# Key projection: where the norm's factors are multiplied in, in how many pieces the weights are split, and which engine does the low parts

**Profiler page.** The page is one execution under the profiler, slowest core; times in us unless marked ns, Lnnn a source line. Parts: engine busy times, 40 slices in busy tenths (PEclk is TensorE's granted clock), DMA queues, the critical chain, the costliest instruction groups (busy, mean ns, idle before and its releaser), DMA issues. The chain is left out here.

```text
span 785.5 us, 13108 instructions; the slowest of 8 cores (771.1 to 785.5 us)
## 1 busy us (share of the span) xinstructions
PE 720.0 (92%) x4849; PEld 679.7 (87%) x4849; DVE 513.8 (65%) x995; ACT 460.7 (59%) x838; POOL 125.7 (16%) x234
## 2 busy tenths in 40 slices
PE   4899999999689989786899999997899999999995
PEld 4798999999579879544799899997899999999995
DVE  3656888778769976745768733685657666554542
ACT  5634656698665799782446465765546565544440
POOL 1342222123217656200000000000000000000000
PEclk9899999999869999888989999998899999999997
DMA  8994576344376764471921200001845555665511
GB/s 252 301 314 128 181 231 190 100 149 137 88 217 143 186 155 111 125 199 32 278 55 29 54 1 28 3 1 52 275 164 164 178 170 181 172 183 165 184 55 57
DMA packets 47902, 111.63 MB, mean 142 GB/s; under 512 B 10432, under 2 KB 25088, under 8 KB 47200
## 3 DMA queue, kind: packets, MB, share of 16 engines
q1 hardware_dynamic: 45472, 103.03, 45.6%
q0 software_dynamic: 2368, 7.79, 2.7%
HBM read 96.26 MB, written 13.42 MB: 140 GB/s over the span
## 5 line engine op out<-in xcount | busy, mean ns | idle before, releaser
L627 PE MATMUL vacc<-vw_hi,vhi 128*128 128x352 f32 (+1 forms) x272 | 88.5, 325 | 0.0
L627 PE MATMUL vacc<-vw_lo,vhi 128*128 128x352 f32 (+1 forms) x272 | 87.5, 322 | 0.0
L627 PE MATMUL vacc<-vw_hi,vlo 128*128 128x352 f32 (+1 forms) x272 | 87.5, 322 | 0.0
L2152 DVE TENSOR_TENSOR fw_lo<-fw_raw,fw_hi 128x1024 fp32r<-128x1024 f32 x42 | 51.4, 1224 | 36.7 <-ACT fw_hi L2108 36.7
L1142 PE MATMUL kacc<-kx_hi,kw_hi 128*128 128x416 f32 x160 | 60.2, 377 | 15.6 <-DVE kw_lo L1200 10.5
L2036 PE MATMUL facc<-fa_hi,fw_hi 128*128 128x272 f32 x256 | 74.4, 290 | 0.0
L2036 PE MATMUL facc<-fU_hi,fw_hi 128*128 128x272 f32 x256 | 74.2, 290 | 0.0
L2036 PE MATMUL facc<-fa_hi,fw_lo 128*128 128x272 f32 x256 | 74.1, 289 | 0.0
L2036 PE MATMUL facc<-fU_hi,fw_lo 128*128 128x272 f32 x256 | 74.1, 289 | 0.0
L2036 PE MATMUL facc<-fU_lo,fw_hi 128*128 128x272 f32 x256 | 73.7, 288 | 0.0
L2036 PE MATMUL facc<-fa_lo,fw_hi 128*128 128x272 f32 x256 | 73.7, 288 | 0.0
(11 more groups left out here) (290 smaller groups left out, 1938.9 us busy)
## 6 DMA issues: line engine op xcount, KB each, us to landing
fw_raw<-w_blocks SPq DMA_DIRECT2D x42, 512.0 KB, 3.7
S_all<-w_blocks SPq DMA_DIRECT2D x30, 512.0 KB, 3.6
DTn<-x_groups SPq DMA_DIRECT2D x40, 208.0 KB, 4.1
vraw<-x_tiles SPq DMA_DIRECT2D x16, 512.0 KB, 4.3
vx_row<-x SPq DMA_DIRECT2D x16, 512.0 KB, 5.2
values<-vz POOLq DMA_DIRECT2D x16, 352.0 KB, 3.6
keys<-late SPq DMA_DIRECT2D x20, 208.0 KB, 2.7
pV<-values SPq DMA_DIRECT2D x4, 1024.0 KB, 14.8
```

Source lines behind the costliest of these rows:

```text
L627: mm = pe.matmul(acc[u % 3][0:rows, 0:HALF_Z], xs[i % 2][:, c, 0:rows], ws[:, c, cols], start=(c == 0 and j == 0), stop=(c == DC - 1 and j ...
L2152: dve.tensor_tensor(w_lo[s % WR][:, :, :], w_raw[s % RAW], w_hi[s % WR][:, :, :].bitcast(F32), ALU.subtract).then_inc(s_wlo, 1)
```

**Timings so far.**

| what | value |
|---|---|
| time, median of 3 runs (lowest, highest) | 785.5 us (783.2, 786.57) |
| the profiled execution's own time; span of its slowest core | 787.29 us; 785.5 us |
| busy share of the span: PE, DVE, ACT, POOL | 92%, 65%, 59%, 16% |
| key stage, first matmul to the start of the last (core 3) | 213.9 to 322.0 us |
| PE's matmul records in the stage | 480, weight load every 0.187 us at the full clock |
| VectorE busy from 265 to 275 us; PE | 9.72 of 10.00 us; 9.45 us |
| ScalarE busy from 285 to 300 us; PE | 14.61 of 15.00 us; 12.91 us |
| 128x1024 split elsewhere in the kernel: ACT high part, DVE low part | 1.05 us, 1.22 us |
| weights' low parts on DVE in this stage | 32 of 128x128, 11.1 us in all |

**Task.**

```
def _rmsnorm(x, g):
    y = x32 * lax.rsqrt(jnp.mean(x32 * x32, axis=-1, keepdims=True) + EPS)
    return (y * g.astype(jnp.float32)).astype(x.dtype)

z = _rmsnorm(h, g) @ w_in          # one projection, its columns cut into
qa, ka, va, qi, ki, wi, qb, kb, vb = jnp.split(z, cuts, axis=-1)
...
logits = jnp.einsum('bqhcd,blhcd->bhcql', qb, kb)   # differential attention uses kb
```

**Change tried.** The factors multiply the tokens (ScalarE's high part with a scale, VectorE's low part as a fused multiply and subtract) in place of the weights. The weights are split without a factor, block 0 in two halves and blocks 1 to 3 whole: five pieces in place of 32. VectorE makes the low parts of all tokens; GpSimd makes the low parts of both halves of the keys up to the last steps. All eight chunks of the first group are loaded ahead of weight blocks 2 and 3.

```diff
--- before.py
+++ after.py
...
     GROUPS = ROWS // TG
     STEPS = GROUPS * KBLK
     XR, RAW = 14, 5
-    POOL_STEPS = STEPS - 1
+    POOL_STEPS = (STEPS - 2, STEPS - 1)
     with ExitStack() as ctx:
         ph = Phase(nc, ctx, "k")
         sb, ps, sem = ph.sb, ph.ps, ph.sem
...
         w_rest = OT[:, :, :].rearrange("p c t -> p (c t)")[:, 0:(KBLK - W_EARLY) * DC * P]\
             .rearrange("p (b c f) -> p b c f", b=KBLK - W_EARLY, c=DC)
 
-        def w_raw(b, c):
-            return w_late[:, b, c, :] if b < W_EARLY else w_rest[:, b - W_EARLY, c, :]
+        def w_raw(b):
+            return w_late[:, b] if b < W_EARLY else w_rest[:, b - W_EARLY]
+
+        w_parts = [(0, slice(0, DC // 2)), (0, slice(DC // 2, DC))] + [(b, slice(0, DC)) for b in range(1, KBLK)]
+
+        def w_split(b, c):
+
+            return 1 + [i for i, (block_b, part) in enumerate(w_parts) if block_b == b and part.start <= c < part.stop][0]
         x_raw = [DTn[:, i * TG:(i + 1) * TG] for i in range(RAW)]
         x_hi = [sb(f"x_hi{i}", [P, TG], F32R) for i in range(XR)]
         x_lo = [sb(f"x_lo{i}", [P, TG], F32R) for i in range(XR)]
...
                 sp.dma_start(RB[g % 2], rinv.rearrange("n p -> (n p)")[key_group(g)].partition_broadcast(P))\
                     .then_inc(s_rb[g % 2], 16)
 
-            for i in range(X_EARLY, RAW):
+            for i in range(X_EARLY, DC):
                 load_x(i)
             for b in range(W_EARLY, KBLK):
                 sp.dma_start(w_rest[:, b - W_EARLY], w_keys[:, b]).then_inc(s_w[b - W_EARLY], 16)
-                if b == W_EARLY:
-                    for i in range(RAW, DC):
-                        load_x(i)
             for i in next_chunks(0):
                 load_x(i)
             sp.dma_start(DTf[:, :], dist_late).then_inc(s_dt, 16)
-            sp.wait_ge(s_wlo, W_EARLY * DC)
+            sp.wait_ge(s_wlo, w_split(W_EARLY - 1, DC - 1))
             load_rb(0)
             load_rb(1)
 
...
                     load_x(i)
                 if s == KBLK:
                     sp.wait_ge(s_q0, 1)
-                    sp.wait_ge(s_wlo, KBLK * DC)
+                    sp.wait_ge(s_wlo, w_split(KBLK - 1, DC - 1))
                 for dst, src in preloads[2 * (s - KBLK):2 * (s - KBLK) + 2] if s >= KBLK else ():
                     sp.dma_start(dst, src).then_inc(s_pre, 16)
                 if b == 0 and 1 <= g < GROUPS - 1:
...
 
         @block.gpsimd
         def _(pool):
-            def split_x(i):
-                pool.wait_ge(s_xhi, i + 1)
-                pool.wait_ge(s_xlo, i)
-                pool.tensor_tensor(x_lo[i % XR][:, :], x_raw[i % RAW], x_hi[i % XR][:, :].bitcast(F32),
-                                   ALU.subtract).then_inc(s_xlo, 1)
             pool.memset(QBs, 0.0).then_inc(s_q0, 1)
             pool.wait_ge(s_q0, 1)
-            for s in range(POOL_STEPS + 1):
-                for i in next_chunks(s):
-                    split_x(i)
-
-                if 0 < s <= POOL_STEPS:
-                    if next_chunks(s):
-                        pool.wait_ge(s_xlo, next_chunks(s)[-1] + 1)
-                    key_low(pool, s - 1, 1, s_klo[1])
-                    pool.wait_ge(s_klo[1], s)
+            for s in range(STEPS):
+                for u in range(2):
+                    if s < POOL_STEPS[u]:
+                        key_low(pool, s, u, s_klo[u])
+                        pool.wait_ge(s_klo[u], s + 1)
 
         @block.tensor
         def _(pe):
...
                     if b == 0:
                         pe.wait_ge(s_xlo, i + 1)
                     if g == 0:
-                        pe.wait_ge(s_wlo, s * DC + c + 1)
+                        pe.wait_ge(s_wlo, w_split(b, c))
                     for j, (ws, xs) in enumerate(((w_hi, x_hi), (w_hi, x_lo), (w_lo, x_hi))):
                         mm = pe.matmul(acc[s % 4][:, 0:TG], ws[:, b, c, :], xs[i % XR][:, :],
                                        start=(c == 0 and j == 0), stop=(c == DC - 1 and j == 2))
...
 
         @block.scalar
         def _(act):
-            def split_w(b, c):
+            def split_w(i):
+                b, part = w_parts[i]
                 if b >= W_EARLY:
                     act.wait_ge(s_w[b - W_EARLY], 16)
-                act.activation(w_hi[:, b, c, :], w_raw(b, c), ACT.Copy, scale=gain_sb[:, c:c + 1]).then_inc(s_whi, 1)
+                act.activation(w_hi[:, b, part, :], w_raw(b)[:, part, :], ACT.Copy).then_inc(s_whi, 1)
 
             def split_x(i):
                 if i >= X_EARLY:
...
                         act.wait_ge(s_mm, g * KBLK + KBLK)
                     else:
                         act.wait_ge(s_xfree, g * (DC - 1) + c + 1)
-                act.activation(x_hi[i % XR][:, :], x_raw[i % RAW], ACT.Copy).then_inc(s_xhi, 1)
+                act.activation(x_hi[i % XR][:, :], x_raw[i % RAW], ACT.Copy,
+                               scale=gain_sb[:, i % DC:i % DC + 1]).then_inc(s_xhi, 1)
 
             def key_high(s):
                 g, b = divmod(s, KBLK)
...
                     act.activation(K[part, 2 * b + u, cols], KF[s % 3][part, :], ACT.Copy).then_inc(s_khi, 1)
 
             for c in range(DC):
+                if c % (DC // 2) == 0:
+                    split_w(c // (DC // 2))
                 split_x(c)
-                split_w(0, c)
-            for b in range(1, KBLK):
-                if b == KBLK - 1:
-                    for i in next_chunks(0):
-                        split_x(i)
-                for c in range(DC):
-                    split_w(b, c)
+            for i in range(2, len(w_parts)):
+                split_w(i)
             for s in range(STEPS):
-                for i in next_chunks(s) if s > 0 else ():
+                for i in next_chunks(s):
                     split_x(i)
                 if s > 0:
                     key_high(s - 1)
...
 
         @block.vector
         def _(dve):
-            def split_w(b, c):
-                dve.wait_ge(s_whi, b * DC + c + 1)
-                dve.scalar_tensor_tensor(w_lo[:, b, c, :], w_raw(b, c), gain_sb[:, c:c + 1],
-                                         w_hi[:, b, c, :].bitcast(F32), ALU.mult, ALU.subtract).then_inc(s_wlo, 1)
+            def split_w(i):
+                b, part = w_parts[i]
+                dve.wait_ge(s_whi, i + 1)
+                dve.tensor_tensor(w_lo[:, b, part, :], w_raw(b)[:, part, :], w_hi[:, b, part, :].bitcast(F32),
+                                  ALU.subtract).then_inc(s_wlo, 1)
 
             def split_x(i):
                 dve.wait_ge(s_xhi, i + 1)
-                dve.wait_ge(s_xlo, i)
-                dve.tensor_tensor(x_lo[i % XR][:, :], x_raw[i % RAW], x_hi[i % XR][:, :].bitcast(F32),
-                                  ALU.subtract).then_inc(s_xlo, 1)
+                dve.scalar_tensor_tensor(x_lo[i % XR][:, :], x_raw[i % RAW], gain_sb[:, i % DC:i % DC + 1],
+                                         x_hi[i % XR][:, :].bitcast(F32), ALU.mult, ALU.subtract).then_inc(s_xlo, 1)
 
             def take(s):
                 g, b = divmod(s, KBLK)
...
                     .then_inc(s_kf, 1)
 
             def low_parts(s):
-                key_low(dve, s, 0, s_klo[0])
-                if s >= POOL_STEPS:
-                    dve.wait_ge(s_klo[1], s)
-                    key_low(dve, s, 1, s_klo[1])
+                for u in range(2):
+                    if s >= POOL_STEPS[u]:
+                        dve.wait_ge(s_klo[u], s)
+                        key_low(dve, s, u, s_klo[u])
 
             for c in range(DC):
+                if c % (DC // 2) == 0:
+                    split_w(c // (DC // 2))
                 split_x(c)
-                split_w(0, c)
-            for b in range(1, KBLK):
-                for c in range(DC):
-                    split_w(b, c)
-            dve.wait_ge(s_wlo, W_EARLY * DC)
+            for i in range(2, len(w_parts)):
+                split_w(i)
+            dve.wait_ge(s_wlo, w_split(W_EARLY - 1, DC - 1))
             for s in range(STEPS):
+                for i in next_chunks(s):
+                    split_x(i)
                 take(s)
                 if s == 0:
                     choice.bound_scores(dve, far)
```

**After the run.** New time over old: 1.0097, so slower.

The changed kernel took 796.85 us (median of 20 runs, lowest 787.23), the kernel before 785.07 us (20 runs). The ratio is 1.0097 (95% interval 1.0067 to 1.0127): slower. The profiled execution took 787.42 us.

A forecast was written before the change was run, and what follows sets the result against it. TensorE was taken to set the key stage's pace but wait at its start and middle: 4 us gained at the start, about 3 in the middle, 2 given back, so 5 us off, to 780.5 us, range 774 to 787.

The forecast's parts named there:

- 2 given back: Steady part of the key stage: 2 us lost where VectorE is full, its work there growing by 4 us.
- The gain at the start: Start of the key stage: with tokens loaded first, the first step ends some 4 us earlier.
- the eighth: Eighth token chunk at the key stage's start: lands near 220.7 us, chunks going on at 1.2 us each.
- The weights' low parts: Start of the key stage: five weight pieces save VectorE about 6 us of its 11.1.
- VectorE's first take: Start of the key stage: held until 234.78 us before, it comes about 5 us earlier.
- The middle: Middle of the key stage: about 3 us gained of TensorE's 6.8 us wait for GpSimd's token low parts.
- the danger: Key stage on VectorE: token low parts stand behind halvings of over 2 us, so are sometimes still late.
- VectorE's extra work: Steady part of the key stage: VectorE gets 4 us more work, and starts it 5 us sooner.
- The other side: Key stage: VectorE stalls at token low parts, TensorE waits for result buffers, half a microsecond a step, 791 us; slower: 0.13.
- VectorE's price per low part: Key stage: 32 token low parts of 1158 ns on GpSimd take VectorE about 0.6 us each, 19 us in all.

**Why the prediction was wrong.**

The forecast was 780.5 us, faster: 4 us gained at the start of the stage, 3 in its middle, and 2 given back. The kernel became slower by a ratio of 1.0097 (1.0067 to 1.0127), and in a second timing by 1.0057 (1.0030 to 1.0083).

**Main cause: VectorE makes the second group's token low parts too late.** While the first token group is multiplied, VectorE also runs the search's passes of 2.3 to 2.7 us. The low parts now stand behind these and the takes (a take is VectorE's reading of a step's result): the last one was done 34.3 us into the stage instead of 31.1, while TensorE was ready for that group 2.9 us earlier than before. The group's first step, the fifth of the stage, took 12.8 us instead of 5.8, and the stage 110.7 instead of 106.9. Changing the engines' roles alone in the kernel before gave a stage of 111.6 us and 788.86 us against 785.03. Cutting those passes from 2064 to 64 scores in the first group, in the changed kernel, brought the step to 4.5 us and the stage to 102.7. All of the change but the roles, without the factors, had a stage of 104.9. Whether another order of the same work on VectorE would do was not tried.

**The gain at the start: right in kind, 2.5 us instead of 4.** The first step fell from 12.1 to 9.6 us. The forecast let tokens go on landing every 1.2 us. They did not come so evenly, but the eighth, on which the end of the step hangs, came when it said: ScalarE began to round it 6.7 us after the first matmul (median of the cores), and the forecast's 220.7 us is 6.8 after that of the core it was read on. The size was wrong because it was read from the sixth tile, 4.1 us sooner by the forecast; the eighth had begun at 9.0 before, so 2.3 us was there to gain, and the step ended some 3 us behind it in both kernels. The weights' low parts did get cheaper as forecast, 5.1 us in five pieces (2.5, 1.4 and 1.2) against 11.1, and were done 7.0 us sooner. But VectorE's first take, forecast about 5 us sooner, came only 2.8 sooner (17.2 us after the first matmul against 20.0): three token low parts now stand ahead of it, and then it waited for the norms, 2.50 us on core 7.

**The middle: the step that failed.** The forecast counted 3 us as gained of the 6.8 for which TensorE waited for GpSimd's token low parts, and 2 as given back where VectorE is full. It named the danger, low parts standing behind halvings (passes of the search) of over 2 us, but took its price from VectorE's extra work, 4 us over the steady part of the stage. The gain came in part: by medians of the cores, the first step of the third group fell from 5.9 to 4.5 us and that of the fourth from 8.2 to 7.3, while that of the fifth group rose from 4.5 to 5.8. The price was far too small: the first step of the second group alone rose by 7.0 us. The 6.8 had come from one core, which did not wait in that step before; the other seven waited 0.4 to 2.6 us for GpSimd there. What mattered was the order of VectorE's work from its first take on. Up to the fifth step it was busy 7.28 of 7.40 us (236.8 to 244.2 us, core 7), and between 247 and 257 us 9.8 of 10, while TensorE's matmuls were busy only 4.6 of these 10. These are two stretches of the changed kernel, core 7; the columns are length, TensorE's matmul and weight-load time, VectorE, ScalarE, GpSimd, granted clock, DMA share, GB/s:

```profile
247.00:252.00 5.00, 1.05 (x5) 0.48 (x3) 4.93 (x7) 2.20 (x4) 1.48 (x3) 0.82 0.22 53
252.00:257.00 5.00, 3.54 (x10) 3.42 (x11) 4.86 (x11) 4.02 (x10) 1.45 (x2) 0.50 0.76 182
```

The kernel before has no such hole around its fifth step (core 3, the same columns):

```profile
240.00:245.00 5.00, 5.00 (x29) 4.96 (x28) 4.79 (x7) 1.90 (x4) 4.70 (x4) 1.00 0.37 85
245.00:250.00 5.00, 5.00 (x28) 4.96 (x27) 4.84 (x8) 3.67 (x7) 2.32 (x3) 1.00 0.67 136
250.00:255.00 5.00, 5.00 (x29) 4.96 (x28) 4.87 (x7) 3.38 (x6) 3.75 (x4) 1.00 0.72 202
```

VectorE was as full there; the difference is what waits behind it in its program.

**The gain at the start could not be kept.** The last tokens of the second group are loaded behind a store that waits for a take, and were rounded by 28.1 us into the stage, against 28.7 before. A TensorE that arrives 3 us sooner mostly waits longer: with all but the roles changed, and no factors, the first step took 9.2 us instead of 12.1, but the fifth 8.8 instead of 5.8.

**The other side was named, with another path.** The forecast's rival had low parts stalling VectorE, so that TensorE waits for result buffers in every step, 791 us. That its time is near the 790.65 us of the second timing is luck: TensorE waited for the low parts themselves, and the whole loss was there after one step, the fifth.

**VectorE's price per low part was too small.** About 0.6 us was forecast; the 40 took 791 ns on average. The factor's form is part of it (652 ns without), and company another: two took 2.04 us at 239.94 while GpSimd ran, and two took 1.20 at 252.77 with GpSimd idle. This price is not the main cause: the three low parts for which TensorE waited in the fifth step took about 0.64 us each (248.77 and 252.77). The Trainium skill, "GPSIMD Engine Reference", section 1 (Specifications), says that GpSimd's SBUF interfaces are shared with VectorE and contended when VectorE reads two SBUF inputs; these two durations agree. Its section 4.1 (Engine selection) puts two-input elementwise work on VectorE, GpSimd being about half as fast. By that rule the token low parts belong on VectorE; the trace agrees on the price of one (591 against 1158 ns), and shows that the cheaper engine was the later one here.

**What to carry to other kernels.**

Before moving work to a faster engine, read in the timeline what stands ahead of it in that engine's program at the moment when the consumer needs it: 0.6 us behind a 2.3 us pass is later than 1.2 us on an idle engine. A stage's sum of busy time hides this; here the first steps, where extra work is bunched, decided. A gain at the start of a stage is kept only if the next group's inputs move with it; here their loads hung on a store and a take, and their low parts on an engine with other work ahead of them.

**What the runs showed of the hardware.**

TensorE's hole cost more than its length: after standing idle for most of 247 to 252 us it was granted 0.82 of its clock in that stretch and 0.50, the lower of its two levels (1.2 of 2.4 GHz), from 252 to 257 (core 7), against 1.00 through the same step before (core 3). From the last low part to the step's end passed 1.7 us instead of 0.7 (medians of the cores).
